# Output projection of a two-row tile: four column blocks in four column groups of the array

**Trace summary.** One profiled execution on the slowest core, in us unless ns is written; L12 is line 12 of the kernel. 1 busy time (PEld: TensorE's weight loads), 2 busy tenths in 40 slices (PEclk: granted clock), 3 DMA queues, 4 the chain that ended last, 5 costly groups with the idle time before them and its releaser, 6 DMA issues.

```text
span 2297.2 us, 33926 instructions; the slowest of 8 cores (2288.0 to 2297.2 us)
## 1 busy us (share of the span) xinstructions
PE 2139.4 (93%) x12718; PEld 1207.1 (53%) x12816; DVE 928.6 (40%) x1688; ACT 835.1 (36%) x1646; POOL 102.4 (4%) x197
## 2 busy tenths in 40 slices
PE   1889999999999999999997999999999999999993
PEld 1345656555565555564444555555555555444441
DVE  1654642463345335432444555455455452100023
ACT  2263541343144214512444555555555552100000
POOL 0000000000000100010000000000000001100000
PEclk7999999999999999999998999999999999999996
DMA  9455454537263824386334343343343347916457
GB/s 200 136 149 120 125 91 76 107 103 124 40 137 90 139 42 127 73 140 129 140 136 100 56 74 65 65 74 67 63 74 68 62 74 137 175 41 120 107 180 249
DMA packets 82220, 245.45 MB, mean 107 GB/s; under 512 B 7294, under 2 KB 45306, under 8 KB 67194
## 3 DMA queue, kind: packets, MB, share of 16 engines
q0 software_dynamic: 27792, 130.28, 33.4%
q1 hardware_dynamic: 54268, 113.00, 15.3%
HBM read 327.63 MB, written 46.35 MB: 163 GB/s over the span
## 4 chain that ended last, share of the span: by engine, by line
PE 84%; DMA 6%; ACT 3%; DVE 3%; issue 3%; SPq 1%; DVEq 0%; ACTq 0%
PE ps L661 29%; PE ps L596 15%; PE ps L677 12%; PE ps L639 6%; PE ps L468 6%; PE ps L459 5%; PE ps L477 3%; DMA y_main<-arena 2%; DMA arena<-xall 2%; PE ps L422 2%; ACT arena L704 1%; DMA arena<-sc 1%; DMA arena<-fgd 1%; PE ps L610 1%; PE ps L487 1%
## 5 line engine op out<-in xcount | busy, mean ns | idle before, releaser
L661 PE MATMUL ps<-arena 128*128 128x384 bf16 (+1 forms) x4224 | 690.9, 326 | 16.8 <-DVE arena L1087 16.8
L661 PEld LDWEIGHTS ps<-arena 128*128 128x128 bf16 x4224 | 410.0, 97 | 297.1 <-issue 20.3
L596 PE MATMUL ps<-arena 128*128 128x384 bf16 (+1 forms) x2304 | 380.3, 326 | 0.0
L677 PE MATMUL ps<-arena 128*128 128x512 bf16 x1552 | 340.4, 379 | 2.1 <-DVE arena L1174 0.4
L596 PEld LDWEIGHTS ps<-arena 128*128 128x128 bf16 x2304 | 224.5, 98 | 147.1
L677 PEld LDWEIGHTS ps<-arena 128*128 128x128 bf16 x1584 | 154.9, 98 | 187.4 <-issue 0.8
L1129 DVE SCALAR_TENSOR_TENSOR arena<-arena 128x1184 f32<-128x1184 f32 x88 | 127.7, 1451 | 272.9 <-ACT arena L866 272.8
L793 ACT ACTIVATE arena<-ps 128x386 f32<-128x386 f32 x144 | 70.4, 492 | 275.7 <-PE ps L596 237.2
L468 PE MATMUL ps<-arena 128*128 128x512 bf16 x640 | 149.2, 379 | 0.0
L639 PE MATMUL ps<-arena 128*128 128x512 bf16 (+1 forms) x626 | 138.2, 379 | 1.7 <-DVE arena L1073 0.8
L459 PE MATMUL ps<-arena 128*128 128x512 bf16 x601 | 136.2, 379 | 2.1
(11 more groups left out here) (139 smaller groups left out, 2058.3 us busy)
## 6 DMA issues: line engine op xcount, KB each, us to landing
arena<-wup POOLq DMA_DIRECT2D x44, 1024.0 KB, 8.0
arena<-xall SPq DMA_DIRECT2D x24, 1024.0 KB, 6.2
arena<-wg POOLq DMA_DIRECT2D x48, 512.0 KB, 12.9
arena<-wdn POOLq DMA_DIRECT2D x44, 512.0 KB, 8.8
arena<-sr SPq DMA_DIRECT2D x64, 256.0 KB, 3.5
nr_s<-arena SPq DMA_DIRECT2D x64, 256.0 KB, 2.2
x1d<-arena SPq DMA_DIRECT2D x9, 1024.0 KB, 4.5
arena<-x1d SPq DMA_DIRECT2D x9, 1024.0 KB, 5.7
```

Source lines behind the costliest of these rows:

```text
L596: ins = e.matmul(ps[:, bank * 512:bank * 512 + c1 - c0], lhsT=G[i % 6][:, kc, :], rhs=hT[:, kc, 126 + c0:126 + c1], start=(kc == 0), stop= ...
L661: ins = e.matmul(ps[:, bank * 512:bank * 512 + c1 - c0], lhsT=wb[:, kc, hf * 128:(hf + 1) * 128], rhs=h2T[:, kc, c0:c1], start=(kc == 0), ...
L677: ins = e.matmul(PSf(bank), lhsT=actT[:, kc, 128 * t:128 * t + 128], rhs=DS[down_slot(pc)][:, kc % 4, :], start=(kc == 0), stop=(kc == NJ ...
```

**Starting point.**

| what | value |
|---|---|
| timed runs | median 2399.19 us of 3 (2295.42 to 2651.86) |
| profiled execution, time | 2298.72 us |
| its span (slowest core) | 2297.2 us; the other cores 2288.0 to 2293.9 |
| TensorE busy | 2139.4 us, 93% of the span |
| VectorE, ScalarE busy | 928.6 us (40%), 835.1 us (36%) |
| matmuls of the output projection, L639 | 138.2 us |
| matmuls of the up projection, L661 | 690.9 us, 4224 of them recorded |
| TensorE on the chain that ended last | 84% |
| mean granted TensorE clock | 0.981 of full speed |

**Computes.**

```
h = rmsnorm(x, g_pre_mix); proj = h @ w_in          # split into pooling, q, k, v and three gates
a = pool_mix(...)                                   # trailing-window means, then w_pool
r = silu(g_ret) * groupnorm(retention(q, k, v))
m = sigmoid(g_a) * a + sigmoid(g_r) * r
x1 = x + rmsnorm(m @ w_out, g_post_mix)             # w_out: 2048 x 2048    <- the change acts here
h2 = rmsnorm(x1, g_pre_ffn)
up = causal_dwconv(h2 @ w_up)                       # needs two rows of context before each core's rows
y = x1 + rmsnorm((gelu(gate) * val) @ w_down, g_post_ffn)
```

**Patch.** Tile 0 puts its four 512-column blocks side by side on the array: block nb is computed in columns 32·nb to 32·nb + 31 and lands in partitions 32·nb and 32·nb + 1 of one PSUM bank. ScalarE copies that bank to SBUF (`yg`), four DMAs on SyncE's queue move the blocks into one two-row buffer `yc`, and the norms of tile 0 read `yc` in place of PSUM. Tile 1 takes the order of the loop that tile 0 had (chunk outside, block inside).

```diff
@@ tensor_program
-                order = ([(kc, nb) for kc in range(16) for nb in (2, 3, 0, 1)] if t == 0 else
+                if t == 0:
+                    claim(0, 1)
+                    for kc in range(16):
+                        w.wait_ge(d_wo[kc], "all")
+                        w.wait_ge(v_m, ("m", kc // 4, kc % 4))
+                        for nb in range(4):
+                            ins = e.matmul(ps[32 * nb:32 * nb + 2, 0:512], lhsT=mT[:, kc, 0:2],
+                                           rhs=WO[:, kc, nb * 512:(nb + 1) * 512], start=(kc == 0), stop=(kc == 15),
+                                           tile_position=(0, 32 * nb), skip_group_check=True)
+                    ins.then_inc(p_out.h, p_out.up(t))
+                    release((0, 1), (a_b, "yc"))
+                    continue
+                order = ([(kc, nb) for kc in range(16) for nb in (2, 3, 0, 1)] if t == 1 else
                          [(kc, nb) for nb in (2, 3, 0, 1) for kc in range(16)])
@@ scalar_program
+                if t == 0:
+                    e.copy(out=yg[0:98, 0:512], in_=ps[0:98, 0:512]).then_inc(a_b.h, a_b.up("yc"))
+                    w.wait_ge(d_yc, "all")
                 w.wait_own(a_b)
-                e.activation(out=bb[t % 2][0:nr, :], in_=ps[0:nr, base * 512:base * 512 + 2048], func=AF.Square,
+                e.activation(out=bb[t % 2][0:nr, :],
+                             in_=yc[0:2, :] if t == 0 else ps[0:nr, base * 512:base * 512 + 2048], func=AF.Square,
                              scale=RD, accum_out=sa).then_inc(a_b.h, a_b.up(("ss", t)))
@@ vector_program
-                e.tensor_tensor(out=yg[0:nr, :], in0=ps[0:nr, base * 512:base * 512 + 2048], in1=GB[0:nr, :],
+                e.tensor_tensor(out=yg[0:nr, :], in0=yc[0:2, :] if t == 0 else ps[0:nr, base * 512:base * 512 + 2048], in1=GB[0:nr, :],
                                 op=ALU.mult).then_inc(v_b.h, v_b.up(("yg", t)))
@@ sync_program
             load_bx(0)
             e.dma_start(out=GB, in_=gvec[0].partition_broadcast(128)).then_inc(d_gb.h, d_gb.up("mix", 16))
             load_bx(1)
+            w.wait_ge(a_b, "yc")
+            for nb in range(4):
+                e.dma_start(out=yc[0:2, nb * 512:(nb + 1) * 512], in_=yg[32 * nb:32 * nb + 2, 0:512]).then_inc(
+                    d_yc.h, d_yc.up("all", 16))
```

More of the change, by code:

```diff
@@ L234, in build_program @@
         place(A["st"], B_W, ("sret", 4 * NF), ("sr", 4 * NF), ("sa", 4 * NF))
-        place(B_MISC, B_W, ("bx0", 8192), ("bx1", 8192), ("yg", 8192), ("bb0", 4096), ("bb1", 4096), ("GB", 8192))
+        place(B_MISC, B_W, ("bx0", 8192), ("bx1", 8192), ("yg", 8192), ("bb0", 4096), ("bb1", 4096), ("GB", 8192), ("yc", 8192))
         place(B_W - 16384, B_W, ("UT", 16384))
@@ L275, in build_program @@
             "a_gl", "a_dn"))
-        d_tab, d_ident, d_cs0, d_cs, d_band, d_wpool, d_u, d_nr, d_np, d_sc, d_nc, d_misc, d_gb = map(S, (
+        d_tab, d_ident, d_cs0, d_cs, d_band, d_wpool, d_u, d_nr, d_np, d_sc, d_nc, d_misc, d_gb, d_yc = map(S, (
             "d_tab", "d_ident", "d_cs0", "d_cs", "d_band", "d_wpool", "d_u", "d_nr", "d_np", "d_sc", "d_nc", "d_misc",
-            "d_gb"))
+            "d_gb", "d_yc"))
         d_x = [S("d_x%d" % i) for i in range(3)]
@@ L299, in build_program @@
                   a_z, a_cast, a_sg, a_b, a_cv, a_gl, a_dn, d_tab, d_ident, d_cs0, d_cs, d_band, d_wpool, d_u, d_nr,
-                  d_np, d_sc, d_nc, d_misc, d_gb] + d_x + d_wk[0] + d_wk[1] + d_qk + d_v + d_g + d_mask + d_st + d_sto
+                  d_np, d_sc, d_nc, d_misc, d_gb, d_yc] + d_x + d_wk[0] + d_wk[1] + d_qk + d_v + d_g + d_mask + d_st + d_sto
                  + d_wo + d_bx + d_x1 + d_ut + d_up + d_dn + d_fg + d_fx + d_dx + d_y)
@@ L362, in build_program @@
         GB = V("GB", 8192)
+        yc = V("yc", 8192)
         UT = [V("UT", 8192, BF16, "p (k n) -> p k n", boff=8192 * i, k=16) for i in range(2)]
```

**Predicted.** TensorE was taken to bound the stage: 10.4 us won, about 18 lost to the gap and 2 to 3 to the clock, given as about 9 us slower on 2297. Predicted 2306 us, range 2291 to 2317.

**Outcome.** The edit hardly moved the run time (+0.45%).

The changed kernel is slower: the ratio of its time to that of the kernel before is 1.0045, with a 95% interval of 1.0025 to 1.0064, about 10 us of 2296. Its executions took 2304.0 to 2306.4 us against 2294.6 to 2295.8. (The medians over all executions, 2306.13 and 2347.49 us, also hold executions of both kernels in which the cores of a die ran at a lower clock; times and ratios here leave those out.)

What follows compares the result with a forecast made beforehand.

Steps and rivals of the forecast that it cites:

- Direction and size: Whole kernel: about 9 us slower, 0.4%, on a base of 2297; chance of staying within 2% 0.96.
- Four column groups cost about a quarter: Tile 0's matmuls on TensorE: side by side they take 3.5 us, not 13.97, winning some 10.4 us.
- The gap: TensorE before tile 0's transposes: idles about 17 us after tile 1's matmuls; tile 2 starts some 7.5 us later.
- the order of the queue alone: SyncE's queue: served in order, it lands the four blocks at about 1084, behind tile 1's rows near 1083.2.
- the other outcome: Small DMAs overtake both loads, norms wait only for the gain, tile 2 starts about 5 us earlier: 2292 us.
- The clock: TensorE after its idle gap: matmuls run slower at first, as in the up projection, costing 2 to 3 us.

**Why the prediction came out as it did.**

The main cause of the measured outcome: tile 0's norms now stand behind four small DMAs that are issued while the DMA engines are busy with 4 MB of other loads (99% busy on the slowest core for about the first 15 us of the wait). ScalarE waits 19.9 us for them in the mean of the cores, TensorE, which executes in program order, idles 18.6 us before the transposes of tile 0, and tile 2 starts 9.6 us later than before, although tile 0's matmuls became 10 us shorter. With the DMAs replaced by four copies on ScalarE (2.39 us), tile 2 starts 6.0 us earlier than before and the ratio is 0.9968 (0.9935 to 1.0001), below the changed kernel's but not clear of 1.

- **Direction and size: right.** 9 us slower (0.4%) was forecast on a base of 2297; the ratio 1.0045 of some 2296 us is 10 us. The forecast's own terms, 10.4 us won against some 18 and 2 to 3 lost, add up to about 10 and not 9.
- **Four column groups cost about a quarter: right.** 60 of the 64 matmuls took 3.41 us; the 64 had taken 13.97. That is 13.97·60/64 = 13.10 to 3.41, a factor of 3.8. The page "TensorE: Matmul & The Clock Gate" of the Trainium skill (Measured speedup vs the span model) has 2.38 for three column tiles at the same 512 columns; this trace has more, with four.
- **A wait that the sum put at nothing:** the last chunk of `w_out` was still landing, and TensorE waited for it 1.4 to 2.7 us. Tile 0 with this wait took 5.6 us in the mean, where 3.5 was forecast. What that cost in the end isn't shown, since TensorE idled 18.6 us behind tile 1 for another reason.
- **The gap: right in size (about 17 us forecast; 17.7 on the slowest core, 18.6 in the mean), wrong in its reason.** The forecast had the blocks wait in a queue served in order, land 0.8 us behind the rows of tile 1, and depend on nothing else. On the slowest core they were read 1.0 us behind the rows, on the other seven 3.3 to 5.3 us behind. Tile 2 was forecast 7.5 us late and was 9.6 late.
- **The step that failed: the wait was put down to the order of the queue alone, and the load on the DMA engines had no term.** From ScalarE's own queue, with nothing ahead of them, the DMAs were still waited for 13.8 us; ahead of the rows on SyncE's queue, 11.4 us. With the queue left as it was and the two 1 MB loads of `w_up` held back, 6.6 us; with both, 4.2. So the order alone takes 8.4 us off 19.9, holding `w_up` alone takes 13.3, and both 15.7: the two overlap, since the place in the queue costs mostly while the engines are shared with `w_up`. That the size came out near was in part luck: the forecast took the rows' landing time from the old trace, and that figure already held the `w_up` loads.
- **The price of the other outcome failed with it.** If the small DMAs overtook the rows, 2292 us was forecast, tile 2 some 5 us earlier than before. With the rows put behind them, tile 2 started 1.6 us later than before and the ratio was 1.0014 (1.0000 to 1.0028). The blocks did not come with the gain either: on the slowest core the gain landed at 1070.7 (issued at 1057.7, 13.0 us to landing) and the blocks were read at 1075.0. Passing the rows did not take the blocks past `w_up`: with its loads held as well, ScalarE's wait fell from 11.4 to 4.2 us.
- **The clock: right.** 2 to 3 us were forecast, priced from the up projection's first matmuls behind its gap of 14.23 us. Before, the granted clock was 1.00 through tile 2's stretch, the upper of its two levels (1.2 and 2.4 GHz). On the slowest core it was 0.91 in the first 5.6 us after TensorE had come to a stand, 0.50, the lower level, in the 12.0 us after that, and 0.88 in the mean over tile 2's stretch. Tile 2 took 15.67 to 16.90 us on the 8 cores where it took 13.99 before: 2.1 us in the mean (16.14 against 13.99).

The sum by what was measured, per core in the mean: from the first matmul of tile 0 to the end of tile 1, 27.8 us before and 19.7 now, 8.1 won; tile 0 starts 0.9 us sooner against the last chunk of `mT`, because the 0.82 us that it used to wait for VectorE are gone; idle before the transposes, 18.6 lost. That makes 9.6 us, by which tile 2 is late. With tile 2's 2.1 us the up projection behind its wait of 10.7 to 14.2 us for h2 starts 11.4 us later (188.5 against 177.1 us after the last chunk of `mT`).

That a DMA's issuing engine buys no DMA engine of its own is also what the Trainium skill says: by "DMA: Bandwidth & Descriptors" (Issuing engines are not separate DMA queues), DMAs issued from the scalar, sync or gpsimd engine run on the same 16 DMA engines and interleave. The run with the DMAs on ScalarE's queue agrees: 13.8 us of waiting against 4.2 when `w_up` and the rows were out of the way.

Left open: how the remaining 13.8 us on ScalarE's queue divide between `w_up` and SyncE's own 2 MB, which were in flight together. Holding the gain and the rows alone was not tried, nor were the four copies with `w_up` held, where the gain that the norms then wait for might land sooner. For the kernel with the DMAs on ScalarE's queue there is no interval.

**What to carry to other kernels.**

A regrouping that looks free by its bytes (16 KB) cost here what the DMA engines were doing at that moment: read the DMA share of the stretch where it will be issued, and what else the same event releases. Here the end of the gates released 4 MB of loads just ahead of it. And when a step off TensorE's own work is fed earlier, ask which instruction in TensorE's program order needs its result: a stretch won before it can come back, as here, as idle time at that instruction.

**What the runs showed of the hardware.**

- ScalarE copied blocks from PSUM partitions 32, 64 and 96 to SBUF partitions 0 and 1 directly: four copies of 2x512 in 2.38 to 2.39 us on every core, about what SyncE took to issue the four DMAs alone (2.56 us).
- The last of four DMAs of 4 KB within SBUF was used 1.5 us after its issue with `w_up` held and only the gain ahead on its queue; 7.9 to 9.4 us after it with the same order and `w_up` loading; and 8.5 to 12.3 us after it from a queue that carried nothing else, with the gain, the rows and `w_up` on the others.
- A DMA of 4 KB on two partitions was no quicker to issue than one of 1 MB: four in 2.55 to 2.57 us, 0.64 us each, against 0.36 us for the gain and 0.42 to 0.60 us for the rows.
